# A 512-column product for two halves of the activations in the up and down projection

## The chip, the cores and the metric

One core of a Trainium2 chip runs the whole program. The metric is the device time of one execution in microseconds; the time of a kernel is the median of its runs.

## What is computed

Two transformer blocks stand one behind the other, for 256 tokens of width 1024 in float32. The change lies in the feed-forward part of the first:

```
h = rmsnorm(x, g_ffn)
u = h @ w_up                                  # 256 x 1024 times 1024 x 5632
f_gate = causal_dwconv(u[:, :2816], conv_f_w) + conv_f_b     # 3 taps over the tokens
f = gelu(f_gate) * u[:, 2816:]
x = x + f @ w_down                            # 256 x 2816 times 2816 x 1024
pg = sigmoid(rmsnorm(x, g_ple) @ w_ple_gate)  # the next stage, "gate" in the kernel
```

rmsnorm multiplies each token by a factor of its own (the reciprocal root of its mean square) and each feature by a gain. The factor of a token can be taken out of every product that is linear in the token.

## The kernel before, in words

**Products.** Activations lie with features on the partitions and the 256 tokens along the free axis. Each float32 operand is split in two: a rounded part ("hi") and the rest ("lo", value less rounded part). A product of a weight block (128 x 128) with a chunk of activations (128 x 256) is three matmuls that add into one PSUM tile: rounded weights times rounded activations, rounded weights times rest, weights' rest times rounded activations (`products`, lines 1893 to 1905, the three matmuls in lines 1901 to 1903). The last product of the second block (lines 2347 to 2349) streams 512 columns of weights instead.

**Units.** Weights come from HBM in units, through a ring of four slots (`RING`): SyncE loads a unit into `raw`, ScalarE rounds it into `w_hi` (`round_unit`, line 787), VectorE, for some units GpSimd, subtracts to get `w_lo` (`rest_of_unit`, lines 1223 and 636), and TensorE multiplies. The rounding of unit u + 3 (`LEAD`) stands in ScalarE's queue with the work on unit u. In the up stage a unit is one output tile with eight blocks; there are 44, gate and value tiles in turn (even and odd), so a pair j is units 2j and 2j + 1. In the down stage a unit has 11 blocks, and two units make one of eight output tiles.

**PSUM.** Tiles of 256 columns take turns in banks 0 to 3, each in the lower half of its bank. Before TensorE writes tile t it waits until tile t - 4 is released (`bank_free`, `tile_release`): in up, a gate tile by the second tap that reads it (`taps_done`), a value tile by the product with gelu (`src_ready`).

**The up stage** is written out for its first four units and its last four, and a loop for those between (four units an iteration). The first two units are multiplied together (`first_pair`): their last two chunks come late, so the rounded part is used before the rest is there (`lagging`). The norm's factors become known only after the first pair; they are copied to `scales` (line 826) and multiplied onto each finished tile in place (`scale_tile`, line 1281). Orders are fixed by hand. For a pair j:
- ScalarE: round unit 2j + 3; gelu of pair j - 1 (line 975); first tap on the gate tile with its bias (line 1019, `tap_ready`); round unit 2j + 4; round the product of pair j - 1 into `f_hi` (line 970).
- VectorE: factor on the gate tile; rest of the product of pair j - 2 (line 1562); rest of unit 2j + 3; factor on the value tile; product of the value tile and gelu of pair j - 1 (`multiply`, line 1590); tap (line 1572); rest of unit 2j + 4; tap.

In the first iteration ScalarE also loads the gelu table and copies the factors ahead of the first tap, and the rounding of unit 6 stands just ahead of the work on unit 3.

**The down stage** reads the 22 chunks of `f_hi` and `f_lo` in order, 11 a unit; the first tile waits for each chunk (`chunk_ready`). VectorE adds each finished tile to X (`add_to_x`, line 1547); ScalarE writes the rounded and gained copy for the next stage (line 814) and its square, GpSimd adds the squares (line 649), and TensorE sums them after the first unit of the gate stage (line 1959).

Of the kernel before, what the change touches and what calls it, by code (L numbers as in the profile page):

```python
# [20 lines left out]
P = 128  # L21
TOK = 256
# [29 lines left out]
RING = 4  # L52
# [226 lines left out]
def build(nc, d):  # L279
# [4 lines left out]
    with ExitStack() as ctx:  # L284
# [44 lines left out]
        h_hi = sb("h_hi", [P, DC, TOK], f32r)  # L329
        h_lo = sb("h_lo", [P, DC, TOK], f32r)  # L330
# [19 lines left out]
        cv = [sb(f"cv{i}", [P, TOK]) for i in range(2)]  # L350
        arena = at[0]
# [14 lines left out]
        f_hi, f_lo = place("f_hi", [P, FC2, TOK], f32r), place("f_lo", [P, FC2, TOK], f32r)  # L366
# [119 lines left out]
        scaled = sem("scaled")  # L486
        gg_ready = sem("gg_ready")
# [48 lines left out]
        def slot(u):  # L536
            return u % RING
# [239 lines left out]
        def _(act):  # L777
# [211 lines left out]

            def feed_forward(name, it, value_conv, w, b, first=False, last_blocks=None, turn=0):  # L990


                base, n0 = UNIT0[name], FF_CHUNK0[name]
                per_pair = 2 if value_conv else 1
                for n in range(RING):
                    q, r = divmod(n, 2)
                    j = 2 * it + q
                    if not (first and n in (1, 2)):
                        round_unit(base + n + LEAD, it, last_blocks if n >= RING - LEAD else 8)
                    if first and n == 0 and name == "up":  # L1000
                        round_unit(base + 1 + LEAD)
                        round_unit(base + 2 + LEAD)
                        load_table(ACT.Gelu_apprx_tanh)
                        keep_scales(name)
                    elif first and n == 0:
                        keep_branch_tok(0, 0)
                        keep_branch_tok(0, 1)
                        round_unit(base + 1 + LEAD)
                        round_unit(base + 2 + LEAD)
                        keep_branch_tok(1, 0)  # L1010
                        keep_scales(name)
                        keep_branch_tok(1, 1)
# [19 lines left out]
            for n in range(DC):  # L1032
# [5 lines left out]
                ahead(UNIT0["down"] + 2 * n + 1)  # L1038
                if n > 0:
# [175 lines left out]
        def _(dve):  # L1215
# [59 lines left out]
            def scale_tile(name, n, t, u, it=0, turn=0):  # L1275
# [5 lines left out]
                nc.vector.tensor_tensor(tile, tile, scales[:, 0, :], ALU.mult).then_inc(scaled, 1)  # L1281

# [310 lines left out]
            def feed_forward(name, it, value_conv, w, first=False, last_blocks=None, turn=0):  # L1593
# [5 lines left out]
                for n in range(RING):  # L1599
# [11 lines left out]
                    scale_tile(name, n, t0 + n, base + n, it, turn)  # L1611
# [21 lines left out]
            for c in range(DC):  # L1633
# [8 lines left out]
                add_to_x("gate", c, bank[slot(TILE0["down"] + c)][:, 0:TOK], (unit_done, u + 2))  # L1642
# [239 lines left out]
        def _(pe):  # L1882
# [9 lines left out]

            def products(ps, s, block0, ks, hi, lo, start, stop, ready=None, w=None):
# [13 lines left out]
            def lagging(tiles, ks, hi, lo, hi_here, lo_here, start, stop):  # L1907

                for k in list(ks) + [None]:
                    if k is not None:  # L1910
                        pe.wait_ge(*hi_here(k))
                        for ps, s in tiles:
                            wh, wl = (part[s][:, k * P:(k + 1) * P] for part in (w_hi, w_lo))
                            nc.tensor.matmul(ps, wh, hi[:, k, :], start=start and k == ks[0], stop=False)
                            nc.tensor.matmul(ps, wl, hi[:, k, :], start=False, stop=False)
                    if k != ks[0]:
                        behind = ks[-1] if k is None else k - 1
                        pe.wait_ge(*lo_here(behind))
                        for ps, s in tiles:
                            last = nc.tensor.matmul(ps, w_hi[s][:, behind * P:(behind + 1) * P],  # L1920
# [68 lines left out]
            def first_pair(name, hi, lo, rounded, ready, norm=None, late=2):  # L1989

                u, t = UNIT0[name], TILE0[name]
                tiles = [(bank[slot(t + n)][:, 0:TOK], slot(u + n)) for n in range(2)]
                for n, (ps, s) in enumerate(tiles):
                    unit_here(u + n)
                    bank_free(t + n)
                    products(ps, s, 0, range(DC - late), hi, lo, True, False,
                             ready if n == 0 else None)
                lagging(tiles, range(DC - late, DC), hi, lo, rounded, ready, False, True)
# [105 lines left out]
            def up_units(it):  # L2104

                for n in range(RING):
# [6 lines left out]
            first_pair("up", h_hi, h_lo, deferred_rounded("up"), deferred_ready("up"), norm="up")  # L2113
            for n in (2, 3):
# [3 lines left out]
                products(bank[slot(t)][:, 0:TOK], slot(u), 0, range(DC), h_hi, h_lo, True, True  # L2118
                         ).then_inc(unit_done, 1)
# [342 lines left out]
```

## Time and profile before

| what | value |
|---|---|
| median of 3 runs | 752.59 us (752.15 to 752.77) |
| the profiled execution, its time | 752.84 us |
| its span, first to last instruction | 750.8 us |
| TensorE busy | 743.0 us, 5950 matmuls |
| VectorE busy | 578.7 us |
| ScalarE busy | 452.0 us |
| GpSimd busy | 210.6 us |

Engines are called PE (matmuls), PEld (weight loads), DVE (VectorE), ACT (ScalarE), POOL (GpSimd) in the rows; L1281 is line 1281 of the kernel. In a timeline each row is start and duration in microseconds, then engine, line, operation, output and inputs with their shapes, and, in brackets, how long the engine stood idle before it and who ended that. Durations of neighbours on one engine overlap a little, so starts, not sums of durations, give the pace.

### The profile page before, as it was taken

How to read it: one execution, taken by the hardware profiler on the slowest of the kernel's cores; microseconds unless marked ns; L12 is line 12 of the kernel's file. 1: busy time of each engine (PE TensorE's matmuls, PEld its weight loads, DVE VectorE, ACT ScalarE, POOL GpSimd, SP SyncE). 2: the span in 40 equal slices, each digit the busy share in tenths (PEclk: the TensorE clock that was granted, in tenths of full speed). 3: DMA queues.
4: the chain of work that ended last, by engine and by line, in shares of the span. 5: the costliest groups of instructions: out<-in, count | busy, mean ns of one | idle time of the engine just before them, and what ended most of it. 6: DMA issues, size and time to landing. Idle time of an engine off the chain costs nothing.

```text
span 750.8 us, 16764 instructions
## 1 busy us (share of the span) xinstructions
PE 743.0 (99%) x5950; PEld 722.7 (96%) x5950; DVE 578.7 (77%) x1049; ACT 452.0 (60%) x765; POOL 210.6 (28%) x136
## 2 busy tenths in 40 slices
PE   9999999999999999999999999999999999999997
PEld 9999999999999999999999999999999999988885
DVE  6899986877887887434987794799999999973333
ACT  7645456556665665445765798876766666643431
POOL 0477642460000000343464003322112212212220
PEclk9999999999999999999999999999999999999999
DMA  8566553565555567544444344365555555666551
GB/s 307 182 217 205 184 166 127 197 201 195 194 180 189 190 204 250 198 162 152 159 161 139 115 134 125 111 199 200 192 190 195 180 184 196 210 212 193 186 179 56
DMA packets 37917, 135.48 MB, mean 180 GB/s; under 512 B 4464, under 2 KB 4720, under 8 KB 37872
## 3 DMA queue, kind: packets, MB, share of 16 engines
q1 hardware_dynamic: 37728, 134.86, 54.4%
q8 instruction: 30, 0.49, 0.3%
q14 instruction: 15, 0.12, 0.1%
q10 hardware_dynamic: 144, 0.00, 0.0%
HBM read 133.80 MB, written 1.05 MB: 180 GB/s over the span
## 4 chain that ended last, share of the span: by engine, by line
PE 89%; DVE 3%; ACT 3%; issue 2%; POOL 1%; DMA 1%; SPq 0%; DVEq 0%; POOLq 0%; ACTq 0%
PE bank L1901 25%; PE bank L1902 25%; PE bank L1903 25%; PE bank L2349 4%; PE bank L2348 4%; PE bank L2347 4%; DVE w_lo L1223 1%; ACT w_hi L787 1%; DMA raw<-in_w_in 1%; POOL X L755 1%; PE bank L2176 1%; ACT score L1079 0%; PE bank L2200 0%; PE bank L1959 0%; DVE sumsq L1813 0%
## 5 line engine op out<-in xcount | busy, mean ns | idle before, releaser
L1901 PE MATMUL bank<-h_hi,w_hi 128*128 128x256 f32 x1372 | 385.9, 281 | 0.3 <-DVE w_lo L1223 0.2
L1902 PE MATMUL bank<-h_lo,w_hi 128*128 128x256 f32 x1372 | 382.9, 279 | 0.0
L1903 PE MATMUL bank<-h_hi,w_lo 128*128 128x256 f32 x1372 | 382.8, 279 | 0.0
L787 ACT ACTIVATE w_hi<-raw 128x1024 fp32r<-128x1024 f32 (+2 forms) x243 | 258.9, 1068 | 93.2 <-PE bank L1903 41.3
L1223 DVE TENSOR_TENSOR w_lo<-raw,w_hi 128x1024 fp32r<-128x1024 f32 (+2 forms) x187 | 236.6, 1268 | 85.9 <-ACT w_hi L787 84.0
L1901 PEld LDWEIGHTS bank<-h_hi,w_hi 128*128 128x128 f32 x1372 | 257.9, 188 | 1.8 <-DVE w_lo L1223 0.7
L1902 PEld LDWEIGHTS bank<-h_lo,w_hi 128*128 128x128 f32 x1372 | 258.0, 188 | 0.0
L1903 PEld LDWEIGHTS bank<-h_hi,w_lo 128*128 128x128 f32 x1372 | 257.9, 188 | 0.0
L636 POOL TENSOR_TENSOR w_lo<-raw,w_hi 128x1024 fp32r<-128x1024 f32 (+1 forms) x56 | 139.0, 2485 | 382.9 <-ACT w_hi L787 374.7
L1281 DVE TENSOR_TENSOR bank<-bank,scales 128x256 f32<-128x256 f32 x116 | 49.5, 430 | 26.3 <-PE bank L1903 17.6
L1572 DVE SCALAR_TENSOR_TENSOR cg<-bank,vec,cg 128x255 f32<-128x255 f32 x108 | 51.5, 476 | 0.7 <-ACT cg L1019 0.6
L2347 PE MATMUL bank<-w_hi,f_hi 128*128 128x512 f32 x128 | 49.9, 390 | 0.0
L2349 PE MATMUL bank<-w_lo,f_hi 128*128 128x512 f32 x128 | 49.9, 390 | 0.0
L2348 PE MATMUL bank<-w_hi,f_lo 128*128 128x512 f32 x128 | 49.9, 390 | 0.0
L1901 PE MATMUL bank<-f_hi,w_hi 128*128 128x256 f32 x176 | 49.1, 279 | 0.0
L1903 PE MATMUL bank<-f_hi,w_lo 128*128 128x256 f32 x176 | 49.1, 279 | 0.0
L1902 PE MATMUL bank<-f_lo,w_hi 128*128 128x256 f32 x176 | 49.1, 279 | 0.0
L649 POOL TENSOR_TENSOR sumsq<-sq,sumsq 128x256 f32<-128x256 f32 x33 | 35.1, 1071 | 49.6 <-ACT sq L811 48.8
L1337 DVE SCALAR_TENSOR_TENSOR conv<-bank,vec,conv 128x256 f32<-128x256 f32 x120 | 48.4, 478 | 0.0
L1562 DVE TENSOR_TENSOR f_lo<-src,f_hi 128x256 f32 (+1 forms) x54 | 43.0, 796 | 0.5 <-ACT f_hi L970 0.5
L970 ACT ACTIVATE f_hi<-src 128x256 f32 (+1 forms) x54 | 22.2, 410 | 31.4 <-DVE src L1590 31.4
L1019 ACT ACTIVATE cv<-bank,vec 128x256 f32<-128x256 f32 x32 | 18.0, 564 | 37.3 <-DVE bank L1281 37.3
(235 smaller groups left out, 963.2 us busy)
## 6 DMA issues: line engine op xcount, KB each, us to landing
raw<-in_w_up SPq DMA_DIRECT2D x108, 512.0 KB, 3.3
raw<-in_w_in SPq DMA_DIRECT2D x53, 512.0 KB, 3.4
raw<-in_w_down SPq DMA_DIRECT2D x32, 512.0 KB, 4.2
raw<-in_w_down SPq DMA_DIRECT2D x16, 704.0 KB, 4.2
raw<-in_w_o SPq DMA_DIRECT2D x8, 512.0 KB, 4.3
raw<-in_w_gate SPq DMA_DIRECT2D x8, 512.0 KB, 3.4
raw<-in_w_out SPq DMA_DIRECT2D x8, 512.0 KB, 3.3
raw<-in_w_b_out SPq DMA_DIRECT2D x4, 512.0 KB, 3.6
```

The lines of the kernel that those rows point to most:

```text
L636: nc.gpsimd.tensor_tensor(w_lo[s][:, cols], raw[s][:, cols], w_hi[s][:, cols].bitcast(f32), ALU.subtract).then_inc(lo_ready[s], 1)
L787: nc.scalar.activation(hi_of(u)[:, cols], raw[s][:, cols], ACT.Copy).then_inc(hi_ready, 1)
L1223: nc.vector.tensor_tensor(lo_of(u)[:, cols], raw[s][:, cols], hi_of(u)[:, cols].bitcast(f32), ALU.subtract).then_inc(lo_ready[s], 1)
L1281: nc.vector.tensor_tensor(tile, tile, scales[:, 0, :], ALU.mult).then_inc(scaled, 1)
L1337: nc.vector.scalar_tensor_tensor(conv[:, i, :], a_pad[i][:, tap:tap + TOK], w, conv[:, i, :], ALU.mult, ALU.add).then_inc(conv_step, 1)
L1572: nc.vector.scalar_tensor_tensor(c[:, k:TOK], source[:, 0:TOK - k], vcol(w, 3 * col + (2 - k)), c[:, k:TOK], ALU.mult, ALU.add).then_inc(t ...
L1901: nc.tensor.matmul(ps, wh, hi[:, k, :], start=start and n == 0, stop=False)
L1902: nc.tensor.matmul(ps, wh, lo[:, k, :], start=False, stop=False)
L1903: last = nc.tensor.matmul(ps, wl, hi[:, k, :], start=False, stop=stop and n == len(ks) - 1)
L2347: nc.tensor.matmul(to, f_hi[:, k, tok], wh, start=start, stop=False)
L2348: nc.tensor.matmul(to, f_lo[:, k, tok], wh, start=False, stop=False)
L2349: return nc.tensor.matmul(to, f_hi[:, k, tok], wl, start=False, stop=stop)
```

## The change

The rounded part and the rest of the activations become the two halves of one tensor (`h`, `f`). A block is now two matmuls: rounded weights times both halves, 512 columns into a whole bank, and weights' rest times the rounded part, 256 columns into the bank's lower half. So a finished tile is the sum of two halves of a bank. ScalarE copies the upper half to SBUF (`keep_rest`, `keep_down_rest`), VectorE adds it to the lower one (`join_halves`, `down_result`). In the up stage only gate tiles get the norm's factor; value tiles, and so `f`, go without, and the factor is multiplied onto the down stage's tiles. The eighth down tile is multiplied as before, but gets the factor too. In `lagging` the first pair's late rests go to the upper half.

```diff
-        h_hi = sb("h_hi", [P, DC, TOK], f32r)
-        h_lo = sb("h_lo", [P, DC, TOK], f32r)
+        h = sb("h", [P, 2, DC, TOK], f32r)
+        h_hi, h_lo = h[:, 0], h[:, 1]
...
+        rest_of = [cv[0], cv[1], ev[2], ev[3]]
...
-        f_hi, f_lo = place("f_hi", [P, FC2, TOK], f32r), place("f_lo", [P, FC2, TOK], f32r)
+        f = place("f", [P, 2, FC2, TOK], f32r)
+        f_hi, f_lo = f[:, 0], f[:, 1]
...
+            def keep_rest(n, it):
+
+                act.wait_ge(unit_done, RING * it + (UNIT0["up"] + n + 1))
+                if not (isinstance(it, int) and it == 0):
+                    if n % 2 == 0:
+                        act.wait_ge(joined, 2 * it + (n // 2 - 1))
+                    else:
+                        act.wait_ge(scaled, RING * it + (SCALED0["up"] + n + 1 - RING))
+                nc.scalar.activation(rest_of[n][:], bank[slot(TILE0["up"] + n)][:, TOK:], ACT.Copy
+                                     ).then_inc(rest_kept, 1)
+
+            def keep_down_rest(c):
+
+                act.wait_ge(unit_done, UNIT0["down"] + 2 * c + 2)
+                if c >= RING:
+                    act.wait_ge(down_step, 2 * (c - RING) + 1)
+                nc.scalar.activation(rest_of[c % RING][:], bank[slot(TILE0["down"] + c)][:, TOK:], ACT.Copy
+                                     ).then_inc(rest_kept, 1)
+
             def feed_forward(name, it, value_conv, w, b, first=False, last_blocks=None, turn=0):
...
+                    if name == "up":
+                        keep_rest(n, it)
                     if r == 0 and not (first and q == 0):
                         gelu(name, j - 1, 1 - q, per_pair)
...
                 ahead(UNIT0["down"] + 2 * n + 1)
+                if n < DC - 1:
+                    keep_down_rest(n)
...
+            def join_halves(name, n, t, it=0):
+
+                tile = bank[slot(t)][:, 0:TOK]
+                dve.wait_ge(rest_kept, RING * it + (n + 1))
+                nc.vector.tensor_tensor(tile, tile, rest_of[n][:], ALU.add
+                                        ).then_inc(joined if n % 2 == 0 else scaled, 1)
+                if n % 2 == 0:
+                    dve.wait_ge(joined, 2 * it + (n // 2 + 1))
+
+            def down_result(c, u):
+
+                tile = bank[slot(TILE0["down"] + c)][:, 0:TOK]
+                dve.wait_ge(unit_done, u + 2)
+                if c < DC - 1:
+                    dve.wait_ge(rest_kept, 2 * FC + c + 1)
+                    nc.vector.tensor_tensor(tile, tile, rest_of[c % RING][:], ALU.add
+                                            ).then_inc(down_step, 1)
+                    dve.wait_ge(down_step, 2 * c + 1)
+                nc.vector.tensor_tensor(tile, tile, scales[:, 0, :], ALU.mult
+                                        ).then_inc(down_step, 1)
+                return tile, (down_step, 2 * c + (2 if c < DC - 1 else 1))
...
-                    scale_tile(name, n, t0 + n, base + n, it, turn)
+                    if name == "up":
+                        join_halves(name, n, t0 + n, it)
+                    if name == "up2" or r == 0:
+                        scale_tile(name, n, t0 + n, base + n, it, turn)
...
-                add_to_x("gate", c, bank[slot(TILE0["down"] + c)][:, 0:TOK], (unit_done, u + 2))
+                add_to_x("gate", c, *down_result(c, u))
...
+            def wide_products(ps, s, block0, ks, both, start, stop, ready=None):
+
+                for n, k in enumerate(ks):
+                    if ready is not None:
+                        pe.wait_ge(*ready(k))
+                    b = block0 + n
+                    wh, wl = (part[s][:, b * P:(b + 1) * P] for part in (w_hi, w_lo))
+                    nc.tensor.matmul(ps[:], wh, both[:, :, k, :], start=start and n == 0, stop=False)
+                    last = nc.tensor.matmul(ps[:, 0:TOK], wl, both[:, 0, k, :], start=False,
+                                            stop=stop and n == len(ks) - 1)
+                return last
...
-                    products(bank[slot(t)][:, 0:TOK], slot(u), 0, range(DC), h_hi, h_lo, True, True
-                             ).then_inc(unit_done, 1)
...
+                    wide_products(bank[slot(t)], slot(u), 0, range(DC), h, True, True
+                                  ).then_inc(unit_done, 1)
...
-                    products(bank[slot(t)][:, 0:TOK], slot(u), 0, range(k * r, k * r + k),
-                             f_hi, f_lo, r == 0, r == per_tile - 1, ready).then_inc(unit_done, 1)
+                    ks, ends = range(k * r, k * r + k), (r == 0, r == per_tile - 1)
+                    if i < DC - 1:
+                        last = wide_products(bank[slot(t)], slot(u), 0, ks, f, *ends, ready)
+                    else:
+                        last = products(bank[slot(t)][:, 0:TOK], slot(u), 0, ks, f_hi, f_lo, *ends, ready)
+                    last.then_inc(unit_done, 1)
```

## Rows read from the trace of the kernel before

**Rows 1.** Page, first part: busy time by engine
```profile
PE 743.0 (99%) x5950; PEld 722.7 (96%) x5950; DVE 578.7 (77%) x1049; ACT 452.0 (60%) x765; POOL 210.6 (28%) x136
```

**Rows 2.** Timeline of TensorE (start, duration), up stage, first and last of 28
```profile
219.82 0.28 PE L1903 MATMUL bank<-h_hi,w_lo 128*128 128x256 f32 x1
...
222.97 0.28 PE L1903 MATMUL bank<-h_hi,w_lo 128*128 128x256 f32 x1
```

**Rows 3.** Timeline of VectorE in the up loop
```profile
220.84 0.43 DVE L1281 TENSOR_TENSOR bank<-bank,scales 128x256 f32<-128x256 f32 x1 [0.91 <-PE bank L1903]
221.18 0.41 DVE L1590 TENSOR_TENSOR src<-bank,ev 128x256 f32<-128x256 f32 x1
...
223.03 0.48 DVE L1572 SCALAR_TENSOR_TENSOR cg<-bank,vec,cg 128x254 f32<-128x254 f32 x1
223.64 0.43 DVE L1281 TENSOR_TENSOR bank<-bank,scales 128x256 f32<-128x256 f32 x1
```

**Rows 4.** Windows, up loop: length, busy PE PEld DVE ACT POOL, clock, DMA, GB/s
```profile
180.00:280.00 100.00, 100.00 (x859) 100.00 (x858) 81.62 (x144) 60.03 (x90) 0.00 (x0) 1.00 0.58 193
```

**Rows 5.** Timeline of TensorE in the last product, ten in a row
```profile
699.76 0.39 PE L2348 MATMUL bank<-w_hi,f_lo 128*128 128x512 f32 x1
...
701.80 0.39 PE L2348 MATMUL bank<-w_hi,f_lo 128*128 128x512 f32 x1
```

**Rows 6.** Timeline of ScalarE, first pairs of the up stage
```profile
173.12 0.39 ACT L826 ACTIVATE scales<-bank 128x256 f32<-128x256 f32 x1
...
176.51 1.05 ACT L787 ACTIVATE w_hi<-raw 128x1024 fp32r<-128x1024 f32 x1
177.46 0.40 ACT L970 ACTIVATE f_hi<-src 128x256 fp32r<-128x256 f32 x1
```

**Rows 7.** Timeline of VectorE and ScalarE, end of the up stage
```profile
288.04 0.43 DVE L1281 TENSOR_TENSOR bank<-bank,scales 128x256 f32<-128x256 f32 x1 [0.33 <-PE bank L1903]
...
291.47 1.36 ACT L787 ACTIVATE w_hi<-raw 128x1408 fp32r<-128x1408 f32 x1
...
292.87 1.63 DVE L1223 TENSOR_TENSOR w_lo<-raw,w_hi 128x1408 fp32r<-128x1408 f32 x1 [0.79 <-ACT w_hi L787]
...
294.41 0.42 DVE L1562 TENSOR_TENSOR f_lo<-src,f_hi 128x256 fp32r<-128x256 f32 x1
```

**Rows 8.** Timeline of VectorE in the gate stage, two dependent steps
```profile
359.06 0.42 DVE L1657 TENSOR_TENSOR bank<-bank,branch 128x256 f32<-128x256 f32 x1
359.52 0.42 DVE L1547 TENSOR_TENSOR X<-bank,X 128x256 f32<-128x256 f32 x1
```

**Rows 9.** Timeline of ScalarE in the up loop
```profile
221.73 0.42 ACT L970 ACTIVATE f_hi<-src 128x256 f32 x1 [1.50 <-DVE src L1590]
222.14 1.06 ACT L787 ACTIVATE w_hi<-raw 128x1024 fp32r<-128x1024 f32 x1
...
224.32 0.57 ACT L1019 ACTIVATE cg<-bank,vec 128x256 f32<-128x256 f32 x1 [0.35 <-DVE bank L1281]
224.78 1.05 ACT L787 ACTIVATE w_hi<-raw 128x1024 fp32r<-128x1024 f32 x1
```

**Rows 10.** Timeline of VectorE, first pairs of the up stage
```profile
173.61 0.77 DVE L1281 TENSOR_TENSOR bank<-bank,scales 128x256 f32<-128x256 f32 x2 [0.56 <-ACT scales L826]
174.67 1.00 DVE L1572 SCALAR_TENSOR_TENSOR cg<-bank,vec,cg 128x255 f32<-128x255 f32 x2 [0.30 <-ACT cg L1019]
...
176.27 0.41 DVE L1590 TENSOR_TENSOR src<-bank,ev 128x256 f32<-128x256 f32 x1
...
181.64 0.43 DVE L1281 TENSOR_TENSOR bank<-bank,scales 128x256 f32<-128x256 f32 x1 [0.63 <-PE bank L1903]
```

**Rows 11.** Timeline of all engines, end of the down stage
```profile
349.64 0.42 DVE L1547 TENSOR_TENSOR X<-bank,X 128x256 f32<-128x256 f32 x1 [1.48 <-PE bank L1903]
...
351.00 0.74 POOL L649 TENSOR_TENSOR sumsq<-sq,sumsq 128x256 f32<-128x256 f32 x1 [2.23 <-ACT sq L811]
...
352.24 0.50 PE L1959 MATMUL bank<-ones_over,sumsq 128*128 128x1 f32 x4
```

More of the change, by code:

```diff
@@ L486, in build @@
         scaled = sem("scaled")
+        rest_kept, joined, down_step = sem("rest_kept"), sem("joined"), sem("down_step")
         gg_ready = sem("gg_ready")
@@ L1905, in products, with lagging @@
                 return last
-            def lagging(tiles, ks, hi, lo, hi_here, lo_here, start, stop):
+            def lagging(tiles, ks, hi, lo, hi_here, lo_here, start, stop, lo_at=0):
                 for k in list(ks) + [None]:
@@ L1913, in lagging @@
                             wh, wl = (part[s][:, k * P:(k + 1) * P] for part in (w_hi, w_lo))
-                            nc.tensor.matmul(ps, wh, hi[:, k, :], start=start and k == ks[0], stop=False)
-                            nc.tensor.matmul(ps, wl, hi[:, k, :], start=False, stop=False)
+                            nc.tensor.matmul(ps[:, 0:TOK], wh, hi[:, k, :], start=start and k == ks[0],
+                                             stop=False)
+                            nc.tensor.matmul(ps[:, 0:TOK], wl, hi[:, k, :], start=False, stop=False)
                     if k != ks[0]:
@@ L1919, in lagging @@
                         for ps, s in tiles:
-                            last = nc.tensor.matmul(ps, w_hi[s][:, behind * P:(behind + 1) * P],
+                            last = nc.tensor.matmul(ps[:, lo_at:lo_at + TOK],
+                                                    w_hi[s][:, behind * P:(behind + 1) * P],
                                                     lo[:, behind, :], start=False,
@@ L1987, in plain_units, with first_pair @@
                         broadcast_rsqrt(norm)
-            def first_pair(name, hi, lo, rounded, ready, norm=None, late=2):
+            def first_pair(name, hi, lo, rounded, ready, norm=None, late=2, both=None):
                 u, t = UNIT0[name], TILE0[name]
-                tiles = [(bank[slot(t + n)][:, 0:TOK], slot(u + n)) for n in range(2)]
+                tiles = [(bank[slot(t + n)], slot(u + n)) for n in range(2)]
                 for n, (ps, s) in enumerate(tiles):
@@ L1995, in first_pair @@
                     bank_free(t + n)
-                    products(ps, s, 0, range(DC - late), hi, lo, True, False,
-                             ready if n == 0 else None)
-                lagging(tiles, range(DC - late, DC), hi, lo, rounded, ready, False, True)
+                    if both is not None:
+                        wide_products(ps, s, 0, range(DC - late), both, True, False,
+                                      ready if n == 0 else None)
+                    else:
+                        products(ps[:, 0:TOK], s, 0, range(DC - late), hi, lo, True, False,
+                                 ready if n == 0 else None)
+                lagging(tiles, range(DC - late, DC), hi, lo, rounded, ready, False, True,
+                        0 if both is None else TOK)
                 if norm:
@@ L2109, in up_units @@
                     bank_free(t + RING, it - 1, (4, 2)[n % 2])
-                    products(bank[slot(t)][:, 0:TOK], slot(u), 0, range(DC), h_hi, h_lo, True, True
-                             ).then_inc(unit_done, 1)
-            first_pair("up", h_hi, h_lo, deferred_rounded("up"), deferred_ready("up"), norm="up")
+                    wide_products(bank[slot(t)], slot(u), 0, range(DC), h, True, True
+                                  ).then_inc(unit_done, 1)
+            first_pair("up", h_hi, h_lo, deferred_rounded("up"), deferred_ready("up"), norm="up", both=h)
             for n in (2, 3):
@@ L2117, in _ @@
                 bank_free(t)
-                products(bank[slot(t)][:, 0:TOK], slot(u), 0, range(DC), h_hi, h_lo, True, True
-                         ).then_inc(unit_done, 1)
+                wide_products(bank[slot(t)], slot(u), 0, range(DC), h, True, True
+                              ).then_inc(unit_done, 1)
                 if n == 2:
@@ L2135, in down_tile @@
                             bank_free(t, it, 2 if per_tile == 2 else 1)
-                    products(bank[slot(t)][:, 0:TOK], slot(u), 0, range(k * r, k * r + k),
-                             f_hi, f_lo, r == 0, r == per_tile - 1, ready).then_inc(unit_done, 1)
+                    ks, ends = range(k * r, k * r + k), (r == 0, r == per_tile - 1)
+                    if i < DC - 1:
+                        last = wide_products(bank[slot(t)], slot(u), 0, ks, f, *ends, ready)
+                    else:
+                        last = products(bank[slot(t)][:, 0:TOK], slot(u), 0, ks, f_hi, f_lo, *ends, ready)
+                    last.then_inc(unit_done, 1)
             for i in range(DC):
```

## The prediction

> **What bounds the kernel now.** I read the page's first part, then a table of windows, then timelines engine by engine around the two stages that change. TensorE is busy for practically the whole span [rows 1]. Busy time of pipelined matmuls proves little, so the spacing of starts was read next: 27 steps between two records of the up stage give (222.97 - 219.82) / 27 = 0.1167 us for a 256-column product [rows 2]. A block (three products) is then 0.350, a unit of eight blocks 2.80, a pair of units 5.60. VectorE agrees: its two factor multiplies on a pair start 2.80 apart, the odd one after 0.91 idle waiting for TensorE [rows 3]. So TensorE sets the pace; in 100 us of this stage VectorE is busy 81.6, ScalarE 60.0, GpSimd not at all, at full granted clock [rows 4]. Both have spare time. What the table does not show is the order in which the two in-order queues hand work to each other, and there I expect the result to be made.
>
> **What TensorE saves.** Per block, two 256-column products with the same weights become one of 512. The last product of the kernel has 512 columns: (701.80 - 699.76) / 9 = 0.2267 [rows 5]. A wide block is 0.2267 + 0.1167 = 0.3433, 0.0067 less; a pair 5.493, a down tile of 22 blocks 7.553 instead of 7.70. Bounds: nothing (two streams of 256 at the old rate), or, were the boundary between the remaining products free too, about 0.01 more; I take the row. Alone this is 22 x 0.107 + 7 x 0.147 = 3.4 us. The Trainium skill, "TensorE: Matmul & The Clock Gate", section "Back-to-back issue gap", gives a warm product N/2.4 + 2.5 ns, by which the merge would save 2.5 ns a block instead of 6.7; the spacing [rows 2, 5] is larger than its figures (109 and 216), so the rows decide, and by the rule the forecast would be about 0.6 higher.
>
> **What the other engines gain in work.** Per pair: two ScalarE copies out of PSUM, for which the copy of the norm's factors is the model (same form and size, 0.39) [rows 6]; two joins on VectorE, like the factor multiply (0.43); and one factor multiply less (the odd one). VectorE's 4.57 us a pair becomes about 5.0, ScalarE's 3.4 about 4.1. Neither fills 5.49, so by load it would be hidden.
>
> **The loop of hand-offs.** By order it is not. Follow the two queues through one pair: copy(even) on ScalarE, join and factor multiply(even) on VectorE, the tap (ScalarE's activation on the gate tile), rounding of weights, copy(odd) on ScalarE, join(odd) and the product with gelu on VectorE, rounding of that product, rounding of weights, copy of the next even. Each stands behind the one before it, by data or by its place in the queue. The links, start to start:
> - copy to join 0.43: 0.39 and 0.04, the gap from a rounding's end to VectorE's start (291.47 + 1.36 to 292.87) [rows 6, 7]; twice
> - join to multiply 0.47: 0.43 and 0.03 between dependent VectorE steps (359.06 to 359.52) [rows 8]
> - multiply to tap 0.68 (223.64 to 224.32) [rows 3, 9]
> - tap to rounding 0.46 (224.32 to 224.78) [rows 9]
> - rounding to copy 0.95, as for the step behind a rounding at 176.51 [rows 6]; twice
> - join to product 0.34, product to its rounding 0.55 (221.18 to 221.73), to the weights' rounding 0.41 [rows 3, 9]
>
> Sum: 0.43 + 0.47 + 0.68 + 0.46 + 0.95 + 0.43 + 0.34 + 0.55 + 0.41 + 0.95 = 5.67 us a pair. That is more than the 5.60 of now and than TensorE's 5.493. In the old kernel the wheel was cut open: VectorE began each unit on TensorE's signal. VectorE's own queue is ready in time: product to second tap's end, then join, takes 223.03 - 221.18 + 0.48, about 2.3, as long as ScalarE's path. Bounds: 0.03 for each of the three gaps after a copy or join, and 0.32 for the 0.41 (a step may start 0.10 before the one ahead ends, as 176.51 + 1.05 to 177.46), give 5.55; 0.10 after each copy, as after the factors' copy (173.12 + 0.39 to 173.61) [rows 6, 10], and as much after the join give 5.85.
>
> Who waits: the bank of an odd unit comes free with its product, one pair late, and TensorE needs it for the odd unit two pairs on. So a loop slower than TensorE stops TensorE at that point.
>
> **The head.** No slack is there at the start. From the factors' copy at 173.12 (behind the table load, so not earlier): first copy 173.41, join 173.84, multiply 174.31, tap 174.78 (a static link, 0.47), second copy 175.24, join 175.67, tap 176.01, both VectorE taps 1.00 (as at 174.67) to 177.01, join(2) 0.08 before their end 176.93, multiply 177.40, tap 177.87, weights' rounding 178.33, copy(3) 179.28, join 179.71, product 180.05, ending at 180.46. The same product started at 176.27 before [rows 10]. Unit 5 needs its bank; in the old trace it ended just before 181.64, so it started at 178.84 [rows 10]. It now starts at about 180.5: **1.7 late**.
>
> **The loop.** Unit 43, the last of up, follows unit 5 by 19 pairs, each 5.67 instead of 5.60: 1.3 more. It started at 288.04 - 2.80 = 285.24 [rows 7] and will at 288.2, 3.0 late.
>
> **The tail.** From the last odd unit's multiply (288.04) to the end of the last hidden chunk's rest (294.41 + 0.42) took 6.79 [rows 7]; the second down unit read that chunk at about 285.24 + 2.80 + 3.85 + 3.50 = 295.4, so it was covered by 0.5. Now the last join stands one loop less 0.75 after the product that released unit 43: 4.92, plus 2 x 0.31 for roundings of 11 blocks (1.36 against 1.05), less 0.31 for two links that lose their loop counters (0.25 and 0.14 of gap, 0.04 outside the loop): 5.2. The chunk is ready 5.2 + 6.8 = 12.0 after unit 43's start, and wanted at 2.75 + 3.78 + 3.43 = 10.0. TensorE stands 2 us; that down unit ends 12.4 after unit 43's start instead of 10.5: **1.9 more**.
>
> **Down.** Six more wide tiles give 6 x 0.147 = 0.88 back; the eighth is left as it was. The copies, joins and factor multiplies of this stage lie beside 7.5 us a tile; behind ScalarE's new wait for a tile's second unit stands a rounding that could not start earlier and is wanted 11 us (three units) later. At its end the factor multiply puts 0.47 ahead of the last add (349.64); behind it hangs GpSimd's sum of squares, which ended at 351.74, 0.5 before TensorE read it at 352.24 [rows 11]. That cover is just used up: nothing, at worst 0.3. The moved factor costs no table load and no DMA; weights' loads keep their order, with ScalarE's and VectorE's halves done over 1 us ahead of use in this schedule. One tensor for both halves keeps their addresses: nothing.
>
> **Sum:** 1.7 + 1.3 + 1.9 - 0.9 = 4.0. The profiled execution took 752.84 (span 750.8 and 2.0 around it), 0.25 over the median of 752.59; on the median that is **756.6**. About 0.2% (1.5 us) is what a measurement can tell from no change.
>
> **Rivals.**
> - *TensorE keeps the pace in the loop* (not slower). Place: the ten links above; the point: their sum at 5.49 or under. Then the loop gains 19 x 0.107 = 2.0, and 1.7 - 2.0 + 1.9 - 0.9 = 0.7 gives 753.3, no change that can be told. For it: my bounds end only 0.06 above. Against: none of the ten is a guess by more than 0.1. 0.15.
> - *All of it is hidden*: head and tail too, 752.6 - 3.4 = 749.2. For it: the loads [rows 4]. Against: the product of the first pair would have to end 1.6 sooner than its own queue lets it. 0.10.
> - *The loop is longer still*: the copy does not overlap the rounding ahead of it (0.10, twice) and the links are 0.10: 6.05, and 1.7 + 8.6 + 1.9 - 0.9 = 11.3, 763.9. For it: waits on a counter in a loop did cost 0.2 ahead of the tap (223.64 + 0.43 to 224.32). Against: there it was the addresses of its operands, and the copy has none. 0.12.
> - *The wide product is no faster than two*: 0.9 is not given back in down, 757.5. Against: the spacing [rows 5]. 0.05.
>
> The forecast keeps 0.58. Its own range is 754.4 (5.55 a pair) to 760.1 (5.85). To hold 8 in 10 the range reaches into the first rival and a little past the forecast's upper bound: 752.8 to 760.6. Faster 0.12 (the second rival and a little), same 0.15, slower 0.73.
>
> **What would show it.** Right: wide products 0.343 a block; in the up loop TensorE idle some 0.15 a pair ahead of odd units, released by the product with gelu, ScalarE without waits on TensorE; a stop of 1.5 to 2 us ahead of unit 5 and of about 2 in the second down unit, on the last chunk's rest. Wrong: VectorE's join waiting for a copy that waits for TensorE (then the pace is TensorE's), or a loop away from 5.67.

## The result and the profile after

The changed kernel took **757.37 us** (median of 4 runs, 757.21 to 757.72) beside 752.68 (752.15 to 754.01) for the kernel before on the same chip: a ratio of **1.006, interval 1.0048 to 1.0073**, or 4.7 us slower. The forecast was 756.6. The profiled execution of after took 757.21, with a span of 755.0.

The page's first part, of after, answers to [rows 1]. TensorE issues 502 matmuls fewer and is busy for 0.7 us *more*. The time is in stops and not in work: of the 4.2 us by which the span grew 3.5 are idle time of TensorE, and stops too short to show as idle are counted as busy (in the loop, below):

```profile
PE 743.7 (98%) x5448; PEld 700.3 (93%) x5448; DVE 594.4 (79%) x1086; ACT 466.1 (62%) x816; POOL 207.3 (27%) x136
```

In this execution TensorE reads the sum of squares at 168.86, in the one of the kernel before at 169.45, so it is 0.59 us ahead. Almost all of that lies ahead of what was changed (the stage's first product starts at 163.30, in the kernel before at 163.85). Wherever a moment of after is set against one of before, 0.59 is added.

**The loop.** The timeline of ScalarE in the up loop, one pair, answers to [rows 9]:

```profile
184.25 0.37 ACT L1001 ACTIVATE cv<-bank 128x256 f32<-128x256 f32 x1
185.54 0.42 ACT L973 ACTIVATE f<-src 128x256 f32 x1 [0.92 <-DVE src L1638]
185.86 1.04 ACT L790 ACTIVATE w_hi<-raw 128x1024 fp32r<-128x1024 f32 x1
186.81 0.36 ACT L1001 ACTIVATE ev<-bank 128x256 f32<-128x256 f32 x1
...
188.46 0.56 ACT L1043 ACTIVATE cg<-bank,vec 128x256 f32<-128x256 f32 x1 [0.69 <-DVE bank L1307]
188.93 1.05 ACT L790 ACTIVATE w_hi<-raw 128x1024 fp32r<-128x1024 f32 x1
189.88 0.37 ACT L1001 ACTIVATE ev<-bank 128x256 f32<-128x256 f32 x1
```

The timeline of VectorE for the same pair, and two products with gelu three and four pairs later, answers to [rows 3]:

```profile
184.65 0.43 DVE L1313 TENSOR_TENSOR bank<-bank,cv 128x256 f32<-128x256 f32 x1 [0.60 <-ACT cv L1001]
184.99 0.41 DVE L1638 TENSOR_TENSOR src<-bank,ev 128x256 f32<-128x256 f32 x1
...
187.23 0.42 DVE L1313 TENSOR_TENSOR bank<-bank,ev 128x256 f32<-128x256 f32 x1
187.78 0.43 DVE L1307 TENSOR_TENSOR bank<-bank,scales 128x256 f32<-128x256 f32 x1
...
190.28 0.43 DVE L1313 TENSOR_TENSOR bank<-bank,ev 128x256 f32<-128x256 f32 x1 [0.61 <-ACT ev L1001]
...
201.99 0.41 DVE L1638 TENSOR_TENSOR src<-bank,ev 128x256 f32<-128x256 f32 x1
...
207.71 0.41 DVE L1638 TENSOR_TENSOR src<-bank,ev 128x256 f32<-128x256 f32 x1
```

Read the two alternately. Copy 184.25, join 184.65 (VectorE stood 0.60 for it), product 184.99, its rounding 185.54 (ScalarE stood 0.92 for it), weights' rounding 185.86, copy 186.81 directly behind it, join 187.23, multiply 187.78, tap 188.46 (0.69), rounding 188.93, copy 189.88. It is the wheel of the prediction, once round in 189.88 - 184.25 = 5.63 us. One link has two paths of the same length: the join at 187.23 shows no wait, as VectorE comes to it from its own second tap just when ScalarE's copy ends (186.81 + 0.36 = 187.17); at the other hand-offs one engine stands for the other. Later turns take 5.63 and 5.72 in turn, 5.68 a pair on average (the product starts at 201.99, 207.71, 213.34, 219.06, 224.69). The waits from 182 to 290 us, in total, times and longest, say the same for all 19 turns:

```profile
ACT f L973 <- DVE src L1638: 17.4, 19, 0.9
ACT cg L1043 <- DVE bank L1307: 13.6, 19, 0.8
DVE bank L1313 <- ACT cv L1001: 6.2, 10, 0.7
DVE bank L1313 <- ACT ev L1001: 5.4, 9, 0.6
PEld bank L1951 <- DVE src L1638: 1.9, 9, 0.2
```

The last line is TensorE's own stop, ahead of odd units and for the product with gelu, as the prediction had it; it shows in nine of the turns and is 5.675 - 5.547 = 0.13 a pair on average (a pair's 16 blocks take 5.547, below). VectorE's wait for TensorE, which opened the units in the kernel before, is gone from the list. There, from 180 to 285 us, it was:

```profile
DVE bank L1281 <- PE bank L1903: 17.0, 19, 0.9
```

The windows view of 100 us of the loop answers to [rows 4]; VectorE went from 81.6 to 86.9 and ScalarE from 60.0 to 68.1. Neither is full, and yet their order sets the pace. TensorE is shown as busy for all of it, its short stops included:

```profile
182.00:282.00 100.00, 100.00 (x567) 86.41 (x565) 86.85 (x160) 68.08 (x124) 0.00 (x0) 1.00 0.55 186
```

**The head.** The timeline of TensorE where unit 4 and unit 5 begin:

```profile
174.97 0.28 PE L1952 MATMUL bank<-h,w_lo 128*128 128x256 f32 x1
176.39 0.50 PE L1951 MATMUL bank<-h,w_hi 128*128 128x512 f32 x1 [1.14 <-DVE cg L1620]
...
179.15 0.28 PE L1952 MATMUL bank<-h,w_lo 128*128 128x256 f32 x1
179.80 0.50 PE L1951 MATMUL bank<-h,w_hi 128*128 128x512 f32 x1 [0.38 <-DVE src L1638]
```

TensorE stops twice in the first pairs: 1.14 us ahead of unit 4, for the second tap of pair 0 (L1620), then 0.38 ahead of unit 5, for the product of pair 0 (L1638). 1.52 together. By starts the loss is larger, since the first wide product after a stop takes 0.33 to its successor (176.39 to 176.72) and not 0.23. In the kernel before, the two units started here:

```profile
175.73 0.39 PE L1901 MATMUL bank<-h_hi,w_hi 128*128 128x256 f32 x1
...
178.64 0.28 PE L1901 MATMUL bank<-h_hi,w_hi 128*128 128x256 f32 x1
```

So unit 4 starts 176.39 + 0.59 - 175.73 = 1.25 late, and unit 5 179.80 + 0.59 - 178.64 = 1.75 late.

**The tail.** The timeline of all engines from the first product of down to the last block of its second unit:

```profile
290.45 0.39 PE L1951 MATMUL bank<-f,w_hi 128*128 128x512 f32 x1
...
299.17 0.42 DVE L1610 TENSOR_TENSOR f<-src,f 128x256 fp32r<-128x256 f32 x1
...
299.65 0.50 PE L1951 MATMUL bank<-f,w_hi 128*128 128x512 f32 x1 [1.75 <-DVE f L1610]
```

VectorE's rest of the last hidden chunk starts at 299.17, and TensorE, which wanted it, stood 1.75 for it. In the kernel before these two products stood here:

```profile
287.84 0.28 PE L1901 MATMUL bank<-f_hi,w_hi 128*128 128x256 f32 x1
...
295.19 0.28 PE L1901 MATMUL bank<-f_hi,w_hi 128*128 128x256 f32 x1
```

So down begins 290.45 + 0.59 - 287.84 = 3.2 late, and this block 299.65 + 0.59 - 295.19 = 5.05: the tail costs 1.85.

**The wide block.** The timeline of TensorE in the down stage, first and last of nine blocks:

```profile
309.81 0.39 PE L1951 MATMUL bank<-f,w_hi 128*128 128x512 f32 x1
310.03 0.28 PE L1952 MATMUL bank<-f,w_lo 128*128 128x256 f32 x1
310.15 0.39 PE L1951 MATMUL bank<-f,w_hi 128*128 128x512 f32 x1
...
312.93 0.39 PE L1951 MATMUL bank<-f,w_hi 128*128 128x512 f32 x1
```

(312.93 - 309.81) / 9 = 0.3467 a block: 0.228 for the 512 columns and 0.118 for the 256 (means from 302 to 345 us), where [rows 2] gave 0.350 and [rows 2, 5] let 0.3433 be expected.

**The end of down** answers to [rows 11]:

```profile
353.76 0.43 DVE L1327 TENSOR_TENSOR bank<-bank,scales 128x256 f32<-128x256 f32 x1 [1.48 <-PE bank L1966]
...
354.23 0.42 DVE L1595 TENSOR_TENSOR X<-bank,X 128x256 f32<-128x256 f32 x1
...
355.58 0.74 POOL L652 TENSOR_TENSOR sumsq<-sq,sumsq 128x256 f32<-128x256 f32 x1 [2.70 <-ACT sq L814]
...
356.37 0.61 PE L2024 MATMUL bank<-ones_over,sumsq 128*128 128x1 f32 x4
```

The factor (L1327) now stands ahead of the last add; TensorE reads the sum of squares 2.61 after VectorE's first step (356.37 - 353.76), in the kernel before 2.60 (352.24 - 349.64). At this point the whole difference is there: 353.76 + 0.59 - 349.64 = 4.71.

### The profile page after: what moved, and what is told of

Its sections match the earlier page's. It is cut to its first block, busy times and chain, and to the rows that moved or that the text cites. A ratio compares the mean times of both kernels' runs of the same rounds, so it can differ in the third digit from the quotient of the medians.

```text
span 755.0 us, 15986 instructions
## 1 busy us (share of the span) xinstructions
PE 743.7 (98%) x5448; PEld 700.3 (93%) x5448; DVE 594.4 (79%) x1086; ACT 466.1 (62%) x816; POOL 207.3 (27%) x136
## 4 chain that ended last, share of the span: by engine, by line
PE 51%; DVE 4%; ACT 3%; issue 2%; POOL 1%; DVEq 0%; POOLq 0%; ACTq 0%
PE bank L1964 11%; PE bank L1966 10%; PE bank L1965 10%; PE bank L1951 4%; PE bank L2423 4%; PE bank L2421 4%; PE bank L2422 4%; PE bank L1952 2%; DVE w_lo L1249 1%; ACT w_hi L790 1%; POOL X L758 1%; PE bank L2250 1%; ACT score L1105 0%; PE bank L2274 0%; DVE sumsq L1864 0%
## 5 line engine op out<-in xcount | busy, mean ns | idle before, releaser
L1964 PE MATMUL bank<-h,w_hi 128*128 128x256 f32 x776 | 217.2, 280 | 0.1
L1965 PE MATMUL bank<-h,w_hi 128*128 128x256 f32 x776 | 216.6, 279 | 0.0
L1966 PE MATMUL bank<-h,w_lo 128*128 128x256 f32 x776 | 216.6, 279 | 0.0
L1964 PEld LDWEIGHTS bank<-h,w_hi 128*128 128x128 f32 x776 | 145.9, 188 | 0.2 <-DVE w_lo L1249 0.2
L1965 PEld LDWEIGHTS bank<-h,w_hi 128*128 128x128 f32 x776 | 145.9, 188 | 0.0
L1966 PEld LDWEIGHTS bank<-h,w_lo 128*128 128x128 f32 x776 | 145.8, 188 | 0.0
L1951 PE MATMUL bank<-h,w_hi 128*128 128x512 f32 x348 | 123.4, 397 | 1.5 <-DVE cg L1620 1.1
L1952 PE MATMUL bank<-h,w_lo 128*128 128x256 f32 x348 | 98.0, 281 | 0.0
L1951 PEld LDWEIGHTS bank<-h,w_hi 128*128 128x128 f32 x348 | 65.3, 188 | 18.3 <-DVE src L1638 2.6
L1964 PE MATMUL bank<-h_hi,w_hi 128*128 128x256 f32 x248 | 71.3, 287 | 0.7 <-DVE h_lo L1261 0.5
L1965 PE MATMUL bank<-h_lo,w_hi 128*128 128x256 f32 x248 | 69.3, 279 | 0.0
L1966 PE MATMUL bank<-h_hi,w_lo 128*128 128x256 f32 x248 | 69.3, 279 | 0.0
L1952 PEld LDWEIGHTS bank<-h,w_lo 128*128 128x128 f32 x348 | 65.8, 189 | 0.0
L1620 DVE SCALAR_TENSOR_TENSOR cg<-bank,vec,cg 128x255 f32<-128x255 f32 x108 | 51.3, 475 | 0.4 <-ACT cg L1043 0.3
L2421 PE MATMUL bank<-w_hi,f 128*128 128x512 f32 x128 | 49.9, 390 | 0.0
L2422 PE MATMUL bank<-w_hi,f 128*128 128x512 f32 x128 | 49.9, 390 | 0.0
L1964 PEld LDWEIGHTS bank<-h_hi,w_hi 128*128 128x128 f32 x248 | 46.6, 188 | 2.0 <-DVE w_lo L1349 0.7
```

The lines of the kernel that those rows point to most:

```text
L1620: nc.vector.scalar_tensor_tensor(c[:, k:TOK], source[:, 0:TOK - k], vcol(w, 3 * col + (2 - k)), c[:, k:TOK], ALU.mult, ALU.add).then_inc(t ...
L1951: nc.tensor.matmul(ps[:], wh, both[:, :, k, :], start=start and n == 0, stop=False)
L1952: last = nc.tensor.matmul(ps[:, 0:TOK], wl, both[:, 0, k, :], start=False, stop=stop and n == len(ks) - 1)
L1964: nc.tensor.matmul(ps, wh, hi[:, k, :], start=start and n == 0, stop=False)
L1965: nc.tensor.matmul(ps, wh, lo[:, k, :], start=False, stop=False)
L1966: last = nc.tensor.matmul(ps, wl, hi[:, k, :], start=False, stop=stop and n == len(ks) - 1)
```

## The experiments

The theory: the loop of hand-offs, with its head and tail, costs all of it, and the down stage nothing. The rivals: the down stage's copies and joins do; the wide product itself is slow, because its columns change width or lie in two pieces; or the engines lack time whatever the order. Each diff is against the changed kernel.

**Up alone.** The down stage multiplies in three products as before and only gets the factor.

```diff
-                if n < DC - 1:
-                    keep_down_rest(n)
...
-                    nc.vector.tensor_tensor(tile, tile, rest_of[c % RING][:], ALU.add
...
-                    if i < DC - 1:
+                    if False:
```

> Wide products, copies and joins in the up stage alone; the down stage has its three 256-column products and only the norm's factor added to its tiles. Hand-off theory (head 1.7, loop about 0.08 a pair for 19 pairs, tail 1.9, nothing given back in down): 757.7 us, against 752.7 before and 757.4 changed. Rival, the down stage's joins and factor cost the time: about 752.7 or less. Rival, the wide products themselves cost TensorE the time (348 of 502 blocks lie in up): about 756.

Measured: 758.34 beside 752.63, ratio 1.0075 (1.0058 to 1.0091). TensorE stops at the same three places, for 1.15, 0.37 and 1.69.

**Down alone.** The up stage multiplies in three products, with the factor on both tiles of a pair, and no tile gets it in down.

```diff
-                    if name == "up":
-                        keep_rest(n, it)
...
-                    if name == "up":
-                        join_halves(name, n, t0 + n, it)
-                    if name == "up2" or r == 0:
-                        scale_tile(name, n, t0 + n, base + n, it, turn)
+                    scale_tile(name, n, t0 + n, base + n, it, turn)
...
-                    wide_products(bank[slot(t)], slot(u), 0, range(DC), h, True, True
+                    products(bank[slot(t)][:, 0:TOK], slot(u), 0, range(DC), h_hi, h_lo, True, True
```

> Wide products, copies and joins in the down stage alone; the up stage as before, factor on gate and value tiles. Hand-off theory: no loop between the queues in this stage, so 7 tiles x 22 blocks x 0.0035 us come back: 752.2 us, and no stop in the up stage. Rival, down's joins cost the time: about 757. Rival, the wide products cost TensorE the time (154 of 502 blocks): about 754.

Measured: 752.11 beside 752.63, 0.9994 (0.9984 to 1.0003), and no stop of TensorE. So the loss lies in the up stage and what hangs on it. The gain of 0.5 fits 154 wide blocks at 0.0033 each (0.51). The interval alone would not exclude the 0.0067 of the prediction (1.0 in all, ratio 0.9986); what does is the spacing of 0.3467 and the next run.

**The wide product alone.** No upper half is copied or added, so the products of the rounded weights with the activations' rest are made but left out of the result. The factor goes onto both tiles of a pair in up, as in the kernel before, and onto none in down.

```diff
-                    if name == "up":
-                        keep_rest(n, it)
...
-                if n < DC - 1:
-                    keep_down_rest(n)
...
-                    if name == "up":
-                        join_halves(name, n, t0 + n, it)
...
-                add_to_x("gate", c, *down_result(c, u))
+                add_to_x("gate", c, bank[slot(TILE0["down"] + c)][:, 0:TOK], (unit_done, u + 2))
```

> Wide products in both stages, but no copy and no join: the products of rounded weights with the activations' rest are made and left out of the result, and the factor is put on gate and value tiles as before. It shows what the products alone are worth. Hand-off theory: TensorE sets the pace everywhere at 0.3465 us a block, 502 x 0.0035 = 1.8 us less: 751.0 us. Rival, the wide products cost the time: 757.

Measured: 750.97 beside 752.63, 0.9976 (0.9966 to 0.9986). The product with gelu follows itself after 5.55 (209.02 to 214.57): TensorE's pace, 16 blocks of 0.3467. The wide product is worth 1.7 us in all, and what copies, joins and the moved factor cost where they stand is 757.37 - 750.97 = 6.4.

**Narrow halves.** The halves, copies and joins stay, but the 512 columns are two products of 256.

```diff
-                    nc.tensor.matmul(ps[:], wh, both[:, :, k, :], start=start and n == 0, stop=False)
+                    nc.tensor.matmul(ps[:, 0:TOK], wh, both[:, 0, k, :], start=start and n == 0, stop=False)
+                    nc.tensor.matmul(ps[:, TOK:], wh, both[:, 1, k, :], start=False, stop=False)
```

> All of the change, but the wide product is two of 256 columns again, the second into the bank's upper half; so TensorE works as before and only the copies, joins and the moved factor are new. Hand-off theory: the loop between ScalarE and VectorE (5.69 us a pair) is longer than TensorE's 5.60 too, so the up stage takes as long as with the change, and only down's 0.5 us are missing: 757.9 us. Rival, the wide products cost the time: 752.7.

Measured: 758.03 beside 752.63, 1.007 (1.0053 to 1.0087). The pace is 5.68 a pair (202.03 to 213.40 in two pairs), the stops are 1.12, 0.35 and 1.55. With TensorE's work slower, the up loop stays where it was: TensorE doesn't set it.

**Copied twice.** Each upper half in up is first copied to a second place as well, which is one more link of 0.28 to 0.39 at two places of the wheel.

```diff
+                nc.scalar.activation(tmp[n][:], bank[slot(TILE0["up"] + n)][:, TOK:], ACT.Copy)
                 nc.scalar.activation(rest_of[n][:], bank[slot(TILE0["up"] + n)][:, TOK:], ACT.Copy
```

> The change with each copy of an upper half in the up stage made twice (once into a spare buffer ahead of the real one). ScalarE has over 1 us a pair to spare. Hand-off theory: a copy's start is 0.28 us ahead of the next step, twice a pair in the loop, so 5.69 becomes about 6.25 a pair, 10.6 us over 19 pairs, and about 1 more at head and tail: 769 us. Rival, TensorE or the sum of loads sets the pace: at most 758.

Measured: 769.33 beside 752.4, 1.0226 (1.0211 to 1.0242). The timeline of VectorE in this kernel shows the product with gelu 6.27 apart, over four products 6.24 on average (204.47 to 223.18):

```profile
204.47 0.41 DVE L1639 TENSOR_TENSOR src<-bank,ev 128x256 f32<-128x256 f32 x1
...
210.74 0.41 DVE L1639 TENSOR_TENSOR src<-bank,ev 128x256 f32<-128x256 f32 x1
```

Twice 0.28 a pair is paid in full, although VectorE and ScalarE have room for it by load.

**Copy first.** The same work; ScalarE's copy stands ahead of the weights' rounding instead of behind it (the first unit excepted), so the wheel loses two links of 0.95.

```diff
+                    if name == "up" and not (first and n == 0):
+                        keep_rest(n, it)
                     if not (first and n in (1, 2)):
                         round_unit(base + n + LEAD, it, last_blocks if n >= RING - LEAD else 8)
...
-                    if name == "up":
+                    if name == "up" and first and n == 0:
                         keep_rest(n, it)
```

> The change with one order turned round: ScalarE copies a unit's upper half ahead of rounding the weights of the third unit on, not behind it (the first unit excepted). The work is the same; both roundings (0.95 us each) leave the loop of hand-offs. Hand-off theory: about 4 us a pair is left in the loop, TensorE sets the pace at 5.54, the wait ahead of unit 5 goes, the one ahead of unit 4 (1.1) stays, the tail's is small: about 752.9 us. Rival, the loads of VectorE and ScalarE set the pace: 757.

Measured: 752.92 beside 752.4, 1.0003 (0.9994 to 1.0013). The product with gelu starts at 205.43, 210.98, 216.53: 5.55, TensorE's pace. The timeline of ScalarE and the list of waits in this kernel (182 to 290 us) show who waits now:

```profile
201.91 0.38 ACT L1001 ACTIVATE cv<-bank 128x256 f32<-128x256 f32 x1 [1.06 <-PE bank L1954]
202.19 1.05 ACT L790 ACTIVATE w_hi<-raw 128x1024 fp32r<-128x1024 f32 x1
...
204.68 0.38 ACT L1001 ACTIVATE cv<-bank 128x256 f32<-128x256 f32 x1 [0.54 <-PE bank L1954]
```

```profile
ACT ev L1001 <- PE bank L1954: 15.2, 20, 1.0
ACT cv L1001 <- PE bank L1954: 14.5, 18, 1.1
DVE bank L1315 <- ACT ev L1001: 3.5, 9, 0.4
ACT cg L1045 <- DVE bank L1309: 0.9, 2, 0.7
```

The copies wait for TensorE, the tap hardly for VectorE any more: the wheel is cut open again. The stop ahead of unit 4 (1.14) and a small one at the tail (0.34) remain. The order of two steps is worth 757.37 - 752.92 = 4.45 us, which is the loop, the stop ahead of unit 5 and most of the tail.

**All moved.** Copy first, and at the head the gelu table, the copies and the first join ahead of two roundings; at the tail the last chunk's rounding and rest ahead of the next unit's weights.

```diff
+                    if name == "up" and not (first and n in (0, 1)):
+                        keep_rest(n, it)
...
+                        load_table(ACT.Gelu_apprx_tanh)
+                        keep_rest(0, it)
+                        keep_rest(1, it)
                         round_unit(base + 1 + LEAD)
                         round_unit(base + 2 + LEAD)
-                        load_table(ACT.Gelu_apprx_tanh)
...
+                        if name == "up":
+                            join_halves(name, 0, t0, it)
...
-                ahead(UNIT0["down"] + 2 * n)
-                if n == 0:
                     round_hidden(CHUNK0["f"], FC - 1, 1)
+                ahead(UNIT0["down"] + 2 * n)
...
-                ahead(u)
-                if c == 0:
                     rest_of_hidden(CHUNK0["f"], FC - 1, 1)
+                ahead(u)
```

> The order of the run with the copy first, and two more moves. Head: the gelu table is loaded and the first two units' halves are copied, the first joined, ahead of the roundings of units 4 and 5. Tail: the last hidden chunk is rounded, and its rest taken, ahead of the next unit's weights. Hand-off theory: TensorE sets the pace everywhere, 1.8 us less than before, some 0.3 of it lost at the head: 751.3 us, under both kernels. Rival, something else holds the stage: 752.9 or more.

Measured: 750.70 beside 752.4, 0.998 (0.9971 to 0.9989): faster than both kernels, with no stop of TensorE left in up or at the tail. Everything that the change can give (the 1.7 of the wide product alone) is then had. The page's first part:

```profile
PE 741.2 (99%) x5448; PEld 701.4 (94%) x5448; DVE 595.1 (79%) x1086; ACT 466.4 (62%) x816; POOL 207.7 (28%) x136
```

**Halves adjacent.** The two halves of a chunk lie side by side, so that the 512 columns are one piece.

```diff
-        h = sb("h", [P, 2, DC, TOK], f32r)
+        h = sb("h", [P, DC, 2, TOK], f32r)
...
-        f = place("f", [P, 2, FC2, TOK], f32r)
+        f = place("f", [P, FC2, 2, TOK], f32r)
...
-                    nc.tensor.matmul(ps[:], wh, both[:, :, k, :], start=start and n == 0, stop=False)
+                    nc.tensor.matmul(ps[:], wh, both[:, k, :, :], start=start and n == 0, stop=False)
```

> The change with the two halves of a chunk side by side, so that the wide product reads 512 columns in one piece and not two of 256 that lie 8 or 32 KB apart. The wide block takes 0.3465 us, where 0.3433 was expected. If the two pieces are the reason: 0.3433 a block, 0.5 us less in down, 756.9 us. If the change of width from product to product is: 0.3465 still, 757.4 us. The up stage is the same in both, its loop is not TensorE's.

Measured: 757.7 beside 752.4, 1.007 (1.0055 to 1.0085), and a block still takes 0.3467 (nine from 308.94 to 312.06). The two pieces are not the cause.

**Widths grouped.** On top of all moved, each unit after the first pair and outside the waits for chunks makes its wide products first and then its narrow ones.

```diff
+                if ready is None:
+                    return wide_then_narrow(ps, s, block0, ks, both, start, stop)
...
+                for part, wide in ((w_hi, True), (w_lo, False)):
+                    for n, k in enumerate(ks):
+                        b = block0 + n
+                        last = nc.tensor.matmul(ps[:] if wide else ps[:, 0:TOK],
```

> The run with all moved, and in each unit (the first pair's first and the first down tile excepted) all wide products ahead of all narrow ones, so that the width changes once a unit and not after every product. TensorE sets the pace there. If each change back and forth of width costs the 0.0032 us that a block took over 0.2267 + 0.1167: 43 units x 7 and 12 units x 10 such changes fewer, 1.3 us less than with all moved, 749.4 us, and spacings of 0.2267 and 0.1167. If the block's 0.3465 has another cause: 750.7 us as with all moved, and 0.3465 in the mean.

Measured: 752.89 beside 752.74, 1.0003 (0.9994 to 1.0012). Both expectations missed: grouping is slower than all moved, by 2.2 us between the medians and by 1.7 between the two ratios. The timeline of TensorE in the up loop (rows of like products are taken together):

```profile
219.23 1.10 PE L1965 MATMUL bank<-h,w_lo 128*128 128x256 f32 x8
220.16 2.03 PE L1965 MATMUL bank<-h,w_hi 128*128 128x512 f32 x8
222.03 1.11 PE L1965 MATMUL bank<-h,w_lo 128*128 128x256 f32 x8
```

Eight narrow products take 220.16 - 219.23 = 0.93 (0.117 each), eight wide ones 222.03 - 220.16 = 1.87 (0.233 each). A block is 0.350, as three narrow products are: the saving is gone. In these two stages the wide product gains only where it alternates with a narrow one.

**Grouped and adjacent.** Both edits together.

> The run with grouped widths, and the two halves of a chunk side by side. Grouped, eight wide products in a row took 0.234 us each and not the 0.2267 of the last product, whose 512 columns lie in one piece. If the two pieces are the reason there: 0.2267 a wide product, 0.343 a block, some 474 blocks x 0.0065 = 3 us less than grouped alone: 749.8 us, TensorE setting the pace. If the moving operand's place is not the reason: 0.234 still, 752.9 us.

Measured: 752.97 beside 752.54, 1.0002 (0.9993 to 1.0011); eight wide products in a row take 0.233 each (219.89 to 221.75). Again no saving, so the pieces are not the cause in a row either.

## Why the prediction was right, and where it was not

- **The loop of hand-offs** was predicted at 5.67 and measured at 5.68. From unit 5 to unit 43, which starts at 287.57, it cost 287.57 - 179.80 - 19 x 5.60 = 1.37, where 1.3 was worked out. It is shown to be the cause: longer by two links it costs 12 us more (copied twice), cut open it costs nothing (copy first), and TensorE's own work doesn't move it (narrow halves). Single links differ: multiply stands 0.55 behind the join and not 0.47, the join 0.40 behind the copy and not 0.43, and the weights' rounding 0.32 and 0.43 behind the product's in turn and not 0.41. That they cancel to 0.01 is luck.
- **The head** was predicted to make unit 5 1.7 late in one stop, and made it 1.75 late in two. The step that failed is the place. The prediction worked out the end of the taps (177.01), but never set it against unit 4, whose bank they release and which began at 175.73 in the kernel before. Unit 4 met a stop of 1.14 and started 1.25 late, and unit 5 met only the rest. The 178.84 for unit 5's old start was read off VectorE's row; TensorE's has 178.64.
- **The end of up.** Head and loop together were predicted to make the last unit 3.0 late; it starts 287.57 + 0.59 - 285.04 = 3.12 late, and down begins 3.2 late.
- **The tail** was predicted as a stop of about 2 on the last chunk's rest, 1.9 in its effect, and was one of 1.75 there, 1.85 in its effect. Behind it TensorE is 5.05 late, where 3.0 + 1.9 = 4.9 was worked out.
- **Down** was mis-sized. A wide block is 0.3467, not 0.3433; the saving a block is 0.0033, half of the term, and a pair on TensorE alone is 5.55 instead of 5.493. Where 0.88 was to be given back, the whole stage gives 0.5 (down alone). In the profile, 5.05 at the tail has become 4.71 at the end: 0.34 given back instead of 0.88 is 0.54 of the 0.7 by which the forecast was short, and the other 0.15 is the 5.05 for 4.9. The Trainium skill, "TensorE: Matmul & The Clock Gate", section "Back-to-back issue gap", gives a warm product taken by itself a gap of N/2.4 + 2.5 ns. By that the merge saves 2.5 ns a block, which was nearer to the measured 3.3 than the 6.7 from the rows; its figures (109 and 216) are smaller than what the traces show here (117 and 228), and the measurement decides. The error was to take the spacing of the last product [rows 5], where 512 columns follow 512 with other operands, for the spacing in a mix.
- **The factor ahead of the last add** cost nothing: the cover was all but used up, as worked out, with 0.05 between GpSimd's end (355.58 + 0.74) and TensorE's read.
- **The rivals.** That TensorE keeps the pace didn't come true as the kernel was written; it does with the copy first, at 752.9 where the rival was priced at 753.3. That these are near is chance: half of the gain that was priced in is missing, and so is most of the tail. "All hidden" was priced at 749.2 with the oversized term; all moved, which is that case, takes 750.7. The longer loop of 6.05 is excluded by the pace, and the copy does overlap the rounding ahead of it (185.86 to 186.81 is 0.95, for a rounding of 1.04). That the wide product is no faster than two is excluded by the wide product alone, in the mix; in a row it holds (widths grouped).

## What to carry to other kernels

When a change adds hand-offs between two in-order queues, walk round the queues once and add up the links, start to start; compare that sum with the pace of the engine that bounds, since busy shares of 87% and 68% hid a loop that was 2% too long. A step that waits for the bounding engine belongs ahead of a long step that waits for nothing of this turn; moving two copies a pair ahead of two roundings was worth about 4.4 us here. Price an instruction from a row where it stands between the same neighbours, and set every late moment against each unit whose buffer hangs on it, not only against the one where the loss is expected.

## What the runs showed of the hardware

A float32 product with 512 columns doesn't have one price. It starts its successor after 0.2267 in the last product [rows 5], 0.228 between narrow products, and 0.233 in a row in up, with the halves adjacent too; a narrow one takes 0.117 to 0.118. After a stop the first wide product takes 0.33. Merging two products of 256 with the same weights saves 3.3 ns a block in alternation and nothing in a row in these two stages. Neither the two pieces of the moving operand nor the change of width is the cause. The last product differs, among other things, in that activations are the stationary side and weights stream by; whether that is it was not tried, and the cause stays open.
